# An encoder block whose bias rows are broadcast straight from SBUF, on another DMA queue

## What was changed

The line of bias values is no longer stored to DRAM first. The broadcast reads `bias_out` in SBUF directly, with the heads outermost (8 x 128 x 512) instead of the 128 copies outermost, and it is issued by SyncE in `sp_tile` at t = 0, after a wait for `bias_ready`, instead of by ScalarE in turn 4. The DRAM tensor `bias_line` and its semaphore go.

```diff
-        bias_in, masked, bias_prod, bias_ready, bias_line_stored, bias_stored = sems(
+        bias_in, masked, bias_prod, bias_ready, bias_stored = sems(
...
-        def bias_spread(act, s, colp):
-
-            if s == 3:
-                act.wait_ge(bias_ready, 1)
-                act.dma_start(bias_line, bias_out[:, :]).then_inc(bias_line_stored, 16)
-            if s == 4:
-                act.wait_ge(bias_line_stored, 16)
-                act.dma_start(bias_rows.rearrange("(h q r) -> q h r", h=HA, q=P),
-                              bias_line.unsqueeze(0).to_broadcast([P, HA, R])).then_inc(bias_stored, 16)
-
         def sp_tile(sp, t, prod_act, prod_dve):
             if t is None:
                 sp.wait_ge(bias_stored, 16)
+            if t == 0:
+                sp.wait_ge(bias_ready, 1)
+                sp.dma_start(bias_rows.rearrange("(h q r) -> h q r", h=HA, q=P),
+                             bias_out[:, :].unsqueeze(1).to_broadcast([HA, P, R])).then_inc(bias_stored, 16)
...
-                first={"sp": load_bias, "dve": bias_mask}, second={"product": bias_product, "dve": bias_scale, "act": bias_spread})
+                first={"sp": load_bias, "dve": bias_mask}, second={"product": bias_product, "dve": bias_scale})
...
-    bias_line = scratch("bias_line", [HA, R])
     bias_rows = scratch("bias_rows", [HA * P * R])
```

More of the change, by code:

```diff
@@ L366, in _, with input_projection @@
                                pattern=[[-1, DH]], channel_multiplier=1).then_inc(made, 1)
-def input_projection(nc, ident, x, norm_mix_g, w_in, bucket_onehot, rel_bias, bias_line, bias_rows, g_cq, g_ckv, qa, ka_hi, ka_lo, va, zc):
+def input_projection(nc, ident, x, norm_mix_g, w_in, bucket_onehot, rel_bias, bias_rows, g_cq, g_ckv, qa, ka_hi, ka_lo, va, zc):
     with Stage(nc) as ctx:
@@ L379, in input_projection @@
         bias_out = sb(nc, ctx, "ip_bias_out", [HA, R])
-        bias_in, masked, bias_prod, bias_ready, bias_line_stored, bias_stored = sems(
-            nc, ctx, *["ip_" + n for n in ("bias_in", "masked", "bias_prod", "bias_ready", "bias_line_stored", "bias_stored")])
+        bias_in, masked, bias_prod, bias_ready, bias_stored = sems(
+            nc, ctx, *["ip_" + n for n in ("bias_in", "masked", "bias_prod", "bias_ready", "bias_stored")])
         zqk = sb(nc, ctx, "ip_zqk", [P, 2, OFF_C])
@@ L1967, in encoder_block @@
                 va = sb(nc, c2, "va", [P, T, KVA, 2 * DH], F32R)
-                input_projection(nc, ident, x[0], norm_mix_g[0], w_in[0], bucket_onehot, rel_bias, bias_line, bias_rows, g_cq[0], g_ckv[0],
+                input_projection(nc, ident, x[0], norm_mix_g[0], w_in[0], bucket_onehot, rel_bias, bias_rows, g_cq[0], g_ckv[0],
                                  qa, ka_hi, ka_lo, va, zc)
```

## The program it belongs to

```python
def rms_norm(x, g):
    return x * lax.rsqrt(jnp.mean(x * x, axis=-1, keepdims=True) + EPS) * g

h = rms_norm(x, norm_mix_g[i])          # x: 1024 x 1024
z = h @ w_in[i]                         # w_in: 1024 x 1184, columns for q, k, v and latents
...
# window attention, per block of 128 queries against 384 keys:
rel = kj - BLK - qi
bias = rel_bias[t5_bucket(rel)]         # 32 buckets x 8 heads
s = einsum('bnqhgd,bnkhd->bnhgqk', qb, kb) * scale + bias
s = where(valid, s, -1e30)              # |i - j| <= 128
```

## Where the time went without the edit

| | |
|---|---|
| median of 3 runs | 1218.76 us (1214.26 to 1219.63) |
| profiled execution: time, span | 1219.63 us, 1217.8 us |
| TensorE busy over the span | 1036.8 us (85%) |
| VectorE, ScalarE busy | 754.0 us (62%), 708.4 us (58%) |
| broadcast `bias_rows<-bias_line`, issue to landing | 10.2 us, issued at 50.9 us |
| `wa_bias<-bias_rows`, issue | 158.9 and 159.4 us |
| TensorE busy from 61 to 100 us | 39.00 of 39.00 us, granted clock 1.00 |
| TensorE busy from 22 to 34 us | 3.95 of 12.00 us, granted clock 0.73 |

### Profiler output for the unedited kernel

One profiled execution on the slowest core, in us unless ns is written; L12 is line 12 of the kernel. 1 busy time (PEld: TensorE's weight loads), 2 busy tenths in 40 slices (PEclk: granted clock), 3 DMA queues, 4 the chain that ended last, 5 costly groups with the idle time before them and its releaser, 6 DMA issues. The chain is left out here.

```text
span 1217.8 us, 16009 instructions
## 1 busy us (share of the span) xinstructions
PE 1036.8 (85%) x5474; PEld 869.5 (71%) x5474; DVE 754.0 (62%) x1206; ACT 708.4 (58%) x1223; POOL 148.9 (12%) x240
## 2 busy tenths in 40 slices
PE   3999759957999999993999857599999999956996
PEld 2799758846888888882888745477777877844884
DVE  5244369835677676772644258268888888835554
ACT  5254358845777777763532236257777777736654
POOL 0000000022211212000000026011231222110000
PEclk9899969978999999996999959799999999987998
DMA  6310010020000000005533259379999999949343
GB/s 233 126 36 1 1 57 23 27 62 1 1 1 19 1 17 0 1 18 170 199 130 126 104 202 355 122 233 378 377 396 377 379 396 377 394 98 342 125 137 122
DMA packets 80661, 187.64 MB, mean 154 GB/s; under 512 B 7219, under 2 KB 17715, under 8 KB 80604
## 3 DMA queue, kind: packets, MB, share of 16 engines
q1 hardware_dynamic: 73756, 167.99, 37.3%
q0 software_dynamic: 4608, 16.78, 5.4%
q10 hardware_dynamic: 2240, 2.13, 0.6%
HBM read 157.50 MB, written 31.47 MB: 155 GB/s over the span
## 5 line engine op out<-in xcount | busy, mean ns | idle before, releaser
L1824 DVE TENSOR_TENSOR ex_w_lo<-ex_raw,ex_w_hi 128x2048 fp32r<-128x2048 f32 x90 | 202.6, 2290 | 52.1 <-ACT ex_w_hi L1772 52.1
L1772 ACT ACTIVATE ex_w_hi<-ex_raw 128x2048 fp32r<-128x2048 f32 x90 | 167.9, 1908 | 12.5 <-PE ex_gp L1709 9.6
L1012 ACT ACTIVATE la_pt_hi<-la_turned 128x512 fp32r<-128x512 f32 x128 | 70.9, 595 | 49.5 <-PE la_turned L894 48.6
L1148 DVE TENSOR_TENSOR la_pt_lo<-la_turned,la_pt_hi 128x512 fp32r<-128x512 f32 x128 | 82.4, 685 | 27.8 <-ACT la_pt_hi L1012 27.2
L1140 DVE TENSOR_REDUCE la_mx<-la_score 128x1 f32<-128x1024 f32 x64 | 77.7, 1214 | 4.2 <-PE la_score L885 4.2
L1004 ACT ACTIVATE la_probs<-la_score,la_nm 128x1024 f32<-128x1024 f32 x64 | 71.6, 1119 | 8.1 <-DVE la_nm L1142 8.0
L894 PE MATMUL la_turned<-ident,la_probs 128*128 128x128 f32 x512 | 70.5, 277 | 5.3 <-DVE la_qk_lo L1135 3.2
L328 PE MATMUL ip_prod<-ip_w_hi,ip_hT_hi 128*128 128x512 f32 (+2 forms) x192 | 69.0, 359 | 3.9 <-DVE ip_w_lo L243 3.1
L894 PEld LDWEIGHTS la_turned<-ident,la_probs 128*128 128x128 f32 x512 | 59.2, 143 | 17.3 <-DVE la_qk_lo L1135 6.7
L329 PE MATMUL ip_prod<-ip_w_lo,ip_hT_hi 128*128 128x512 f32 (+2 forms) x192 | 67.6, 352 | 0.0
L330 PE MATMUL ip_prod<-ip_w_hi,ip_hT_lo 128*128 128x512 f32 (+2 forms) x192 | 67.1, 350 | 0.0
(11 more groups left out here) (305 smaller groups left out, 2786.4 us busy)
## 6 DMA issues: line engine op xcount, KB each, us to landing
ex_raw<-in_w_e_gate_dram SPq DMA_DIRECT2D x32, 1024.0 KB, 12.3
ex_raw<-in_w_e_up_dram SPq DMA_DIRECT2D x32, 1024.0 KB, 12.1
ex_raw<-in_w_e_down_dram SPq DMA_DIRECT2D x32, 1024.0 KB, 12.6
ip_rows<-in_x_dram SPq DMA_DIRECT2D x8, 512.0 KB, 3.9
oq_rows<-y SPq DMA_DIRECT2D x8, 512.0 KB, 5.9
oq_w_raw<-in_w_out_dram SPq DMA_DIRECT2D x16, 256.0 KB, 8.5
op_res<-in_x_dram SPq DMA_DIRECT2D x8, 512.0 KB, 4.8
x_acc<-op_xo SPq DMA_DIRECT2D x8, 512.0 KB, 2.9
```

The costliest lines, as they stand in the source:

```text
L1012: act.activation(pt_hi[:, g % 2, 4 * b:4 * b + 4, j * P:(j + 1) * P], bank(u, b, last)[:, :].rearrange("p (k q) -> p k q", k=4), ACT.Copy) ...
L1148: dve.tensor_tensor(here(pt_lo), bank(u, b, last)[:, :].rearrange("p (k q) -> p k q", k=4), view32(here(pt_hi)), ALU.subtract).then_inc(lo ...
L1772: act.activation(w_hi[:, u, :], raw[:, u, :], ACT.Copy).then_inc(hi_ready[u], 1)
L1824: dve.tensor_tensor(w_lo[:, u, :], raw[:, u, :], view32(w_hi[:, u, :]), ALU.subtract).then_inc(lo_ready[u], 1)
```

## Expected

The prediction took TensorE to bound the input projection, fed by x's row tiles. A late tile 3 (31 us past the slack), tile 4's load (about 2) and lower clock (about 2) summed to +35 us: 1254 us, range 1224 to 1263.

## Timing with the edit

Run time went up by 2.9%.

The changed kernel takes 1252.44 us (median of 4 runs, 1251.08 to 1254.13) against 1218.55 us for the kernel before, timed beside it. The ratio is 1.0287, 95% interval 1.0267 to 1.0308: 34 us slower. The profiled execution has a span of 1251.9 us against 1217.8.

A forecast was written before the change was run, and what follows sets the result against it.

The forecast's parts named there:

- What bounds the stage: Input projection: TensorE runs tile after tile without a gap from 34 us, so time lost there comes out at the end.
- What the change takes away is worth nothing: Two DMA issues on ScalarE's queue and a 16 KB trip through DRAM held nothing up, so dropping them gains nothing.
- Which load is caught: SyncE's queue: x tile 3, formerly issued at 29.57 us, now queues behind the 2 MB broadcast; slack is 1.1 us.
- How slow the broadcast is: Broadcast from eight neighbouring SBUF partitions: two engines' worth, 53 GB/s, 39 us, with tile 3 at 76 to 77 us.
- The other case that the prediction weighed: Broadcast shared by eight engines: 12 us, tile 3 near 50 us, +4 to +9 us; no separate chance given.
- The two small terms: Input projection: tile 4's load waits on tile 2's scaling, about 2 us; TensorE returns at lower clock, about 2 us.
- the main term: Input projection: x tile 3 comes 32 us late behind the broadcast, 31 us past the slack.
- The way to no change: All 16 engines carry the broadcast in 5 to 6 us, tile 3 lands by 45, time stays 1219 us; same 0.12.

## Afterwards

### Why the prediction was right

The kernel lost 34 us because the load of x tile 3 stood in SyncE's queue behind a 2 MB broadcast that ran at 49 GB/s for 43 us; TensorE sat idle for 34.55 us in one stretch until the tile had come.

**What bounds the stage: right.** The prediction said that TensorE runs without gaps in the input projection from 34 us on and that what it loses there comes out at the end. There was one gap of 0.85 us in the kernel before, in front of a column bank at 53.53 us, which matters only for the small terms below. TensorE lost its time in one pause of 34.55 us, the read of the bias in the next stage moved by 34.1 us, and the span grew by 34.1 us.

**What the change takes away is worth nothing: not disproved.** It said that the two DMA issues on ScalarE's queue and the small trip through DRAM held nothing up. With the new broadcast moved behind the last tile load, where no tile waits for it, the kernel took 1218.12 us against 1218.16: no gain that can be measured (ratio 0.9976 to 1.0016, so a gain of up to 3 us would not show).

**Which load is caught: right.** It named x tile 3, which ScalarE squares before it takes the root of tile 2. That square went from 45.08 to 78.92 us. With the source in DRAM, spread over all engines, and the same early place in the queue the kernel took 1218.68 us, and with the source in SBUF and a late place 1218.12 us. So the loss needs both: a slow transfer, and a needed one behind it in the queue.

**How slow the broadcast is: right in mechanism, and off by a tenth.** It gave 39 us, at two engines' worth of the best rate, 53 GB/s. Measured: 49 GB/s and 43 us. It had the broadcast start at 35 us, and it was issued at 33.16, so tile 3 was squared at 78.92 us where 76 to 77 was forecast. The main cause of the outcome is this rate, together with the place ahead of tile 3. The same broadcast with its eight source rows on partitions 0, 4, ... 28 in place of 0 to 7 ran at about 205 GB/s and the kernel took 1221.40 us, ratio 1.0030, instead of 1252.44, ratio 1.0287. It kept about half of the engines busy too; so about 31 of the 34 us come from where the rows lie. The other case that the prediction weighed, eight engines at their own rate, 12 us in all and 4 to 9 us lost, is what that run shows with its rows apart, at 10 us and 3 us lost.

The Trainium skill, SBUF — State Buffer, section on the DMA port swizzle, says that the partitions reached decide the bandwidth, that four neighbours share a port, and gives about 27 GB/s for a port. Worked out from that figure, partitions 0 to 7 reach two ports and, as an estimate, 54 GB/s, and partitions 0, 4, ... 28 eight ports and 218 GB/s. The traces agree: 49 GB/s, and slices of 164 to 218 GB/s. That a group of four is the unit is the page's; the runs here show two spacings only.

The Trainium skill, DMA: Bandwidth & Descriptors, section on why a DMA increments its semaphore by 16, says that the sizes of the outermost dimensions set how many of the 16 engines carry a DMA: the largest number up to 16 that divides them, so eight for eight heads. The trace agrees: a DMA share of 0.46 while only the broadcast ran.

**The two small terms: off, and the total close in part by luck.** To 31 us for the late tile it added about 2 us for tile 4's later load and about 2 us for the lower clock. TensorE's transposes moved by 32.75 us (48.78 to 81.53), less than tile 3 did, since the transposes before were 1.1 us later than they could be. The start of the last column bank moved by 34.21 us (53.53 to 87.74), so 1.46 us came in between. They are all clock: the eight transposes and the 24 matmuls of the middle bank, most of them at 1.2 GHz, took 6.21 us with no idle time, where the same work took 3.9 us and then 0.85 us of waiting for ScalarE. Tile 4 did cost ScalarE a wait, 4.62 us, but 4.51 before as well, and the slow matmuls hid it from TensorE. So the clock cost 2.3 us and gave 0.85 us back; tile 4 cost nothing. So the main term was 1.75 us too small (31 against 32.75) and the two small ones together 2.5 us too large (4 against 1.46), and the sum of +35 us met +34.

**The way to no change: ruled out.** It would have needed all 16 engines and 5 to 6 us. The broadcast kept about half of them busy for 43 us. Even at 205 GB/s, with the source rows four partitions apart, tile 3 made TensorE wait 2.19 us.

### What to carry to other kernels

Before a DMA is put on a queue that feeds a tight pipeline, work out how long it takes from where its source lies, and not from its bytes alone: 2 MB from eight neighbouring partitions took 43 us, from eight partitions four apart 10 us (at 205 GB/s), and from DRAM some 6 (at the 330 to 440 GB/s of its run). Then ask which needed load stands behind it, and how much slack that load has. If nothing reads the result soon, issue it behind the last urgent load: the slowest form of this broadcast was free there.

### What was not expected of the hardware

- Another queue is no shelter. With the slow broadcast on ScalarE's queue the x tile loads on SyncE's took up to 19.6 us instead of 3 to 7, and the kernel took 1235.93 us, 1.4% more than before. I had expected fair turns from the start and 1 to 5 us more. Half of the tile's 0.52 MB moved at once, none for the next 12 us, and the other half within 4 us while the broadcast went on at 45 GB/s. What sets the 12 us was not tried. The Trainium skill, DMA: Bandwidth & Descriptors, section "Issuing engines are not separate DMA queues", says that DMAs of all issuers run on the same 16 engines and interleave; the trace agrees that the queue of the issuer separates nothing.
- A DMA issue can itself last long: the load of x tile 3 right behind the slow broadcast took 13.74 us to issue, where 0.33 us is usual, and even the half of the tile that found free engines moved only after that, from 48 us on. SyncE had nothing else to do; what such an issue would do to an engine that also computes was not tried.
